# State-space decays of the main block: differences of running sums, spread by DMA, in place of a product with a mask

### What is the reference?

```python
acs = jnp.cumsum(dtc * a.reshape(SSM_GROUPS, r), axis=2)
diff = acs[:, :, :, None] - acs[:, :, None, :]
causal = jnp.tril(jnp.ones((CHUNK, CHUNK), dtype=bool))[None, None, :, :, None, None]
lmat = jnp.exp(jnp.where(causal, diff, -jnp.inf))
cb = jnp.einsum('bclgn,bcsgn->bclsg', cc, bc)
y_diag = jnp.einsum('bclsgr,bcsgrp->bclgrp', cb[..., None] * lmat, xdt)
```

### What does the change do?

The running sums of da over the main block's tokens (one row of 128 for each head) stand in PSUM already, from `S_er`. They are now copied to `c_row`, written to DRAM, and read back with each group's eight rows (4 KB) spread over all 128 partitions, into `diff[g]`: 512 KB for each group, the first two groups behind tile `U_POST + 30`, the others behind tile `U_POST + 39`. One more small product in `S_e0` gives the same sums with the tokens on the partitions (`cum_tok`). GpSimd subtracts them, and adds `after`, which is 0 where s <= l and -1e30 elsewhere. ScalarE takes exp from `diff[g]` in place of PSUM. The masked products of `S_da` on TensorE are gone.

```diff
                 if q == FIRST_TILE[U_POST + 18]:
                     sp.wait_ge(S("e_row"), 1)
-                    sp.dma_start(scratch, e_row[0:HEADS, :]).then_inc(S("e_out"), 16)
+                    sp.dma_start(scratch[0], e_row[0:HEADS, :]).then_inc(S("e_out"), 16)
+                    sp.dma_start(scratch[1], c_row[0:HEADS, :]).then_inc(S("e_out"), 16)
...
+                for b in range(2):
+                    if q == FIRST_TILE[U_POST + (30, 39)[b]]:
+                        sp.wait_ge(S("hs_ps" if b else "xr_lo"), 1)
+                        for g in (2 * b, 2 * b + 1):
+                            rows = scratch[1][g * HG:(g + 1) * HG, :].rearrange("h n -> (h n)")
+                            sp.dma_start(diff[g][:, :], rows.unsqueeze(0).to_broadcast([P, HG * P])).then_inc(S("sums_in"), 16)
...
+                    pe.matmul(PS[:, 5, 5 * HEADS:6 * HEADS], c_("tri", P), da1, start=True, stop=True)
...
-                elif kind == "S_da":
-                    g, = arg
-                    pe.wait_ge(S("r1"), g + 1)
-                    if g:
-                        pe.wait_ge(S("da_exp"), g)
-                    else:
-                        pe.wait_ge(S("xdt1"), 1)
-                    for i, r in enumerate((r1h[g % 2], r1l[g % 2])):
-                        for z in range(2):
-                            last = pe.matmul(PS[:, 4 + z, :], aft_r[:, :], r[:, z * 512:(z + 1) * 512], start=i == 0, stop=i == 1)
-                    last.then_inc(S("da_ps"), 1)
...
-                    A_(aft_r[:, :], c_("aft", P), ACT.Copy)
...
+                    A_(c_row[0:HEADS, :], PS[0:HEADS, 4, SM:SM + P], ACT.Copy)
                     A_(e_row[0:HEADS, :], PS[0:HEADS, 4, 0:SM + P], ACT.Exp).then_inc(S("e_row"), 1)
...
+                    A_(cum_tok[:, :], PS[:, 5, 5 * HEADS:6 * HEADS], ACT.Copy)
...
-                    act.wait_ge(S("da_ps"), g + 1)
+                    act.wait_ge(S("diff"), g + 1)
                     if g >= 2:
                         act.wait_ge(S("db_ps"), g - 1)
-                    A_(lm[g % 2][:, :], flat(4, 2), ACT.Exp).then_inc(S("da_exp"), 1)
+                    A_(lm[g % 2][:, :], diff[g][:, :], ACT.Exp).then_inc(S("da_exp"), 1)
...
-                    for r, d in ((r1h[g % 2], da_h), (r1l[g % 2], da_l)):
-                        ins = TT(by_head(r[:, :], HG), d[:, g * HG:(g + 1) * HG].unsqueeze(2).to_broadcast([P, HG, P]),
-                                 c_("tri", P).unsqueeze(1).to_broadcast([P, HG, P]), ALU.mult)
-                    ins.then_inc(S("r1"), 1)
+                    pool.wait_ge(S("sums_in"), (g // 2 + 1) * 2 * 16)
+                    pool.wait_ge(S("e0_act"), 1)
+                    heads = cum_tok[:, g * HG:(g + 1) * HG].unsqueeze(2).to_broadcast([P, HG, P])
+                    d = by_head(diff[g][:, :], HG)
+                    TT(d, d, heads, ALU.subtract).then_inc(S("diff_own"), 1)
+                    pool.wait_ge(S("diff_own"), g + 1)
+                    TT(d, d, after[:, :].unsqueeze(1).to_broadcast([P, HG, P]), ALU.add).then_inc(S("diff"), 1)
...
-                    own.do(nc.vector.tensor_copy(da_h[:, :].bitcast(F32R), da_tok[:, HEADS:2 * HEADS]))
-                    TT(da_l[:, :], da_tok[:, HEADS:2 * HEADS], da_h[:, :], ALU.subtract)
+                    TSC(after[:, :], c_("tri", P), 1.0, FAR_BELOW, ALU.subtract, ALU.mult)
```

More of the change, by code:

```diff
@@ L67 @@
 WARM = 12
+FAR_BELOW = 1e30
 TAB = {}
@@ L403, in build @@
         xr0 = take("xr0", INNER, F32R)
-        r1h, r1l = ([at(f"{n}{b}", HG * P, at_ + i * HG * P * 4, F32R) for b, at_ in enumerate((where["r1"], where["xr0"]))]
-                    for i, n in enumerate(("r1h", "r1l")))
+        diff = [at(f"diff{g}", HG * P, where["r1" if g < 2 else "xr0"] + (g % 2) * HG * P * 4) for g in range(GROUPS)]
         x_rep, b_rep = at("x_rep", XJ * SR, where["yc_op"]), at("b_rep", GROUPS * SR, where["yc_op"] + XJ * SR * 4)
         assert XJ * SR + GROUPS * SR <= 2 * KD * M and where["wo_op"] == where["yc_op"] + KD * M * 4
-        aft_r, aft0_r, da_h, da_l = take("aft_r", P, F32R), take("aft0_r", SB, F32R), take("da_h", HEADS), take("da_l", HEADS)
+        aft0_r = take("aft0_r", SB, F32R)
         da0_r = take("da0_r", HEADS)
@@ L414, in build @@
         e_small, ea = take("e_small", XJ * SM), take("ea", 3 * HEADS)
-        e_row = take("e_row", SM + P)
+        e_row, c_row, cum_tok, after = take("e_row", SM + P), take("c_row", P), take("cum_tok", HEADS), take("after", P)
         dec0, dec1 = take("dec0", HEADS), take("dec1", HEADS)
@@ L557, in heads_of @@
             def heads_of(hh, lo, hi):
-                rows = scratch[:, lo:hi].rearrange("(j r) n -> r j n", r=2)[hh]
+                rows = scratch[0][:, lo:hi].rearrange("(j r) n -> r j n", r=2)[hh]
                 return rows.unsqueeze(0).to_broadcast([64, XJ, hi - lo])
@@ L581, in _ @@
                     sp.wait_ge(S("e_row"), 1)
-                    sp.dma_start(scratch, e_row[0:HEADS, :]).then_inc(S("e_out"), 16)
+                    sp.dma_start(scratch[0], e_row[0:HEADS, :]).then_inc(S("e_out"), 16)
+                    sp.dma_start(scratch[1], c_row[0:HEADS, :]).then_inc(S("e_out"), 16)
                 if q == FIRST_TILE[U_POST + 20]:
-                    sp.wait_ge(S("e_out"), 16)
+                    sp.wait_ge(S("e_out"), 2 * 16)
                     for hh in range(2):
                         sp.dma_start(by_head(e_small[64 * hh:64 * hh + 64, :], XJ), heads_of(hh, 0, SM)).then_inc(S("e0_in"), 16)
+                for b in range(2):
[4 more added lines that the diff above has]
+                            sp.dma_start(diff[g][:, :], rows.unsqueeze(0).to_broadcast([P, HG * P])).then_inc(S("sums_in"), 16)
                 if q == FIRST_TILE[U_POST + 34]:
@@ L884, in _ @@
                     pe.wait_ge(S("g_sum"), g + 1)
-                    pe.wait_ge(S("da_exp"), GROUPS)
+                    pe.wait_ge(S("xdt1"), 1)
                     if g >= 2:
@@ L1849 @@
     nc = bacc.Bacc("TRN2", target_bir_lowering=False, num_devices=NCORES)
-    scratch = nc.dram_tensor("e_rows", (HEADS, SM + P), F32, kind="Internal").ap()
+    scratch = [nc.dram_tensor("e_rows", (HEADS, SM + P), F32, kind="Internal").ap(), nc.dram_tensor("c_rows", (HEADS, P), F32, kind="Internal").ap()]
     A = {n: nc.dram_tensor(f"in_{n}", x.shape, F32, kind="ExternalInput").ap() for n, x in arrays[0].items()}
```

### What did one profiled run look like?

One profiled execution on the slowest core, in us unless ns is written; L12 is line 12 of the kernel. 1 busy time (PEld: TensorE's weight loads), 2 busy tenths in 40 slices (PEclk: granted clock), 3 DMA queues, 4 the chain that ended last, 5 costly groups with the idle time before them and its releaser, 6 DMA issues.

```text
span 746.6 us, 13671 instructions; the slowest of 8 cores (743.9 to 746.6 us)
## 1 busy us (share of the span) xinstructions
PE 734.6 (98%) x5469; PEld 725.2 (97%) x5469; DVE 424.3 (57%) x949; ACT 255.4 (34%) x456; POOL 158.7 (21%) x248
## 2 busy tenths in 40 slices
PE   8999999999999999999999999999999999999996
PEld 8999999999999999999999999999899999999996
DVE  4146973357978778788785213356712455653135
ACT  2333343365333333323324353255500333231032
POOL 1000110022533423324303015263000022220000
PEclk9999999999999999999999999999999999999998
DMA  8999891010010111110128776895677799888862
GB/s 243 326 313 319 261 291 59 29 58 29 30 57 29 32 54 29 43 44 29 56 71 237 174 209 182 247 300 173 205 239 233 224 325 315 270 257 250 285 205 106
DMA packets 41710, 127.63 MB, mean 171 GB/s; under 512 B 6544, under 2 KB 10416, under 8 KB 41520
## 3 DMA queue, kind: packets, MB, share of 16 engines
q1 hardware_dynamic: 40928, 124.95, 54.6%
q10 hardware_dynamic: 720, 1.82, 0.9%
HBM read 123.62 MB, written 3.13 MB: 170 GB/s over the span
## 4 chain that ended last, share of the span: by engine, by line
PE 93%; DVE 3%; ACT 1%; DMA 1%; issue 1%; SPq 0%; DVEq 0%; ACTq 0%
PE PS L675 53%; PE PS L642 29%; PE PS L767 3%; PE PS L758 2%; DMA w_raw<-in_w 1%; DVE conv L1353 1%; PE PS L692 1%; PE PS L873 1%; PE PS L870 1%; PE PS L860 0%; PE PS L801 0%; PE PS L844 0%; PE PS L843 0%; DVE yb_op L1691 0%; PE PS L835 0%
## 5 line engine op out<-in xcount | busy, mean ns | idle before, releaser
L675 PE MATMUL PS<-nf,w_raw 128*128 128x146 f32 (+3 forms) x1280 | 170.6, 293 | 0.0
L675 PEld LDWEIGHTS PS<-nf,w_raw 128*128 128x128 f32 x1280 | 166.6, 190 | 1.0 <-issue 0.5
L642 PE MATMUL PS<-p_hi,w_hi 128*128 128x348 f32 x504 | 110.7, 328 | 0.0
L1202 POOL COPY pre<-tab 128x3 f32<-128x3 f32 x24 | 71.6, 2985 | 169.2 <-DVE conv L1353 124.8
L642 PE MATMUL PS<-p_hi,w_lo 128*128 128x348 f32 x480 | 102.5, 322 | 0.0
L642 PE MATMUL PS<-p_lo,w_hi 128*128 128x348 f32 x480 | 102.3, 321 | 0.0
L675 PE MATMUL PS<-gh,w_raw 128*128 128x146 f32 (+1 forms) x736 | 92.0, 287 | 0.0
L675 PEld LDWEIGHTS PS<-gh,w_raw 128*128 128x128 f32 x736 | 91.8, 189 | 0.0
L1353 DVE SCALAR_TENSOR_TENSOR conv<-pre,tab,conv 128x522 f32<-128x522 f32 (+1 forms) x132 | 86.9, 721 | 5.5 <-ACT conv L1069 4.5
L642 PEld LDWEIGHTS PS<-p_hi,w_hi 128*128 128x128 f32 x504 | 83.6, 188 | 0.1
L642 PEld LDWEIGHTS PS<-p_lo,w_hi 128*128 128x128 f32 x480 | 81.1, 188 | 0.0
(11 more groups left out here) (289 smaller groups left out, 895.4 us busy)
## 6 DMA issues: line engine op xcount, KB each, us to landing
w_raw<-in_w SPq DMA_DIRECT2D x212, 512.0 KB, 5.5
xp<-in_xp SPq DMA_DIRECT2D x8, 449.0 KB, 14.6
w_raw<-in_w SPq DMA_DIRECT2D x8, 384.0 KB, 4.4
h_str<-in_hs ACTq DMA_DIRECT2D x1, 1024.0 KB, 9.2
e_main<-e_rows SPq DMA_DIRECT2D x2, 512.0 KB, 10.7
out_ssm<-h_str SPq DMA_DIRECT2D x4, 256.0 KB, 7.9
w_raw<-in_w SPq DMA_DIRECT2D x8, 128.0 KB, 2.8
out_ssm<-h_win SPq DMA_DIRECT2D x4, 256.0 KB, 9.4
```

Of the source, the lines that this page charges most:

```text
L642: last = pe.matmul(slot_p(n)[:, c, :], w, chunk(t, k, W, c * WC, (c + 1) * WC), start=k == 0 and z == 0, stop=k == KD - 1 and z == len(pai ...
L675: last = pe.matmul(slot(n), w_raw[q % NR][:, kk * P:(kk + 1) * P], operand(n, k), start=k == 0, stop=k == nk_all - 1)
L1202: pool.tensor_copy(pre[ci % 2][:, 0:XH], tab[:, TAB["st_xbc"] + ch * XH:TAB["st_xbc"] + (ch + 1) * XH]).then_inc(S("pre_st"), 1)
```

### How fast was the old version?

| | |
|---|---|
| median time | 748.63 us |
| the profiled execution's own time | 748.63 us |
| its span, slowest core (all cores) | 746.6 us (743.9 to 746.6) |
| granted TensorE clock of the cores | 0.994 to 0.999 |
| TensorE matmul busy | 734.6 us (98%), 5469 instructions |
| VectorE busy | 424.3 us (57%) |
| ScalarE busy | 255.4 us (34%) |
| GpSimd busy | 158.7 us (21%) |
| share of TensorE in the chain that ended last | 93% |
| DMA | 127.63 MB, mean 171 GB/s |

### Faster or slower?

The kernel needs nearly the same time, 0.44% less.

The changed kernel takes 745.72 us (median of 6 runs, 744.82 to 746.29) against 749.09 us for the kernel before (median of 6, 748.22 to 749.34): 3.37 us less, ratio 0.9956 with a 95% interval of 0.9946 to 0.9967. Two single executions of the experiments, of 869.62 us (products put back) and 849.85 us (transfers doubled), in which the cores of one die ran at a granted clock of 0.81 to 0.84, are left out of all comparisons.

The account below looks back on a forecast made before the run. The prediction took TensorE to bound the kernel where the change acts: 3.71 us of masked products removed and 0.34 us for one product added made -3.4 us, that is 745.2 us, with a range of 743.8 to 747.9.

Parts of the forecast that it names:

- The four sets of masked products: Masked products of S_da on TensorE: removing them takes 0.93, 0.92, 0.93 and 0.93 us off the chain, together 3.71 us.
- The added product: One new 128 x 32 product in S_e0 on TensorE, priced at 0.34 us from its neighbour of the same shape.
- The sum: TensorE's removed products, 3.71 us, against one added product, 0.34 us: -3.4 us, giving 745.2 us.
- GpSimd's passes: Two passes of unchanged size per group, beside the path; may begin earlier, no longer waiting for TensorE's products.
- The last stretch on VectorE: Before the second mixer's output product: leaves TensorE almost no slack, but starts from the last S_db and moves forward with it.
- The semaphores awaited: xr_lo and hs_ps, awaited by SyncE for the spread transfers, should already be set when SyncE arrives.
- The ring of 8 weight tiles: Weight queue feeding TensorE: 8 tiles cover 15.9 us, a tile lands in 6.3 us, leaving about 9.6 us of slack.
- e_main: Pair of 512 KB DRAM transfers, landing in 10.7 us without a TensorE wait; the spread transfers should be cheaper.
- the way to the other side: Spread as slow as e_main or slower, weight tiles over 5 us late: about 751 us; chance of slower 0.08.

### Why was the prediction right, and where it was not?

The main cause of the result: TensorE bounds this stretch without a gap, and the change takes 3.7 us of products from it. With four sets of products of the same cost put back alone, at 0.94, 0.93, 0.93 and 0.93 us in the chain, the kernel took 749.01 us again, 1.0007 (0.9998 to 1.0016) of the kernel before, for 0.9950 without them.

- *The four sets of masked products leave the chain, 3.71 us.* Right. The stretch from the S_x1 transposes to the last S_db (the products that use the decays) shrank from 38.30 to 34.59 us, 3.71 us, and every other stretch of the chain stayed within 0.1 us, but for the one with the added product.
- *The added product costs 0.34 us.* Mis-sized: it took 0.22 us. The row that I took as its measure was that of another product of the same shape in the same step, which in the changed kernel again took 0.34 us; why the added one is shorter is not shown. The sum was -3.4 us; by the chain it is -3.71 + 0.22 = -3.5 us. The measured medians differ by 3.37 us, and on the chip of the experiments by 3.73 us, so the times alone could not tell the two sums apart.
- *The forecast of 745.2 us.* It came out at 745.72 us. The forecast started from 748.63 us, the median of the first three runs of the kernel before; with all six this median is 749.09 us, which accounts for the half microsecond.
- *GpSimd's passes lie beside the path and may begin earlier.* Beside the path, yes: with the spread transfers left out GpSimd did 7 us of its work earlier, and the time stayed. Earlier in the changed kernel, hardly. Only the second group began clearly sooner, by 2.1 us. Before the third GpSimd stood 13.7 us for the spread rows, where it had stood 12.9 us for the mask products, and the last pass ended at 497.1 us, for 496.7 us before. The passes that add the mask took 2.4 to 3.4 us, for 1.9 to 2.9 us of the second passes before, which also cost nothing.
- *The last stretch on VectorE moves forward with the last S_db.* Right: 18.73 us from there to the end of S_hm, for 18.72 us, and the same wait of 0.4 us.
- *The semaphores awaited before each pair of spread transfers are set when SyncE arrives.* Right: both pairs were issued at once, at 450.5 and 472.9 us.
- *The ring of 8 weight tiles has about 9.6 us of slack, and the spread transfers, with rows of 4 KB, are cheaper than the 10.7 us of e_main, an older pair of 512 KB transfers in pieces of 512 bytes.* The conclusion held and the argument did not. The conclusion: with the transfers left out the kernel took 744.43 us, for 744.52 us with them. The argument failed in both terms. The transfers landed in 9.9 us (median), hardly faster than e_main in the same stretch (10.8 us). And the 9.6 us took the median landing of a tile, 6.3 us, over a stretch in which the kernel before already had tiles that landed after 11 to 14 us, behind e_main. The slack that counts is that of the tile with the least of it, on the worst core: the time from its landing until TensorE starts on it. That was 1.3 us before the change. In the changed kernel it was used up on one core in each of two profiled executions, which gave 0.28 and 0.16 us back. With every spread transfer made twice, 2 MB more, tiles took up to 20.1 us, TensorE waited up to 5.9 us on a core, and the kernel took 750.18 to 752.39 us. So the way to the other side that I had named, late weights, had just begun, and that it cost the changed kernel so little was in part luck. I had given it 751 us; it happened to be what the doubled kernel took.

What stays open: what one pair more would cost was not tried. The trace of the doubled kernel says that each pair did harm. On four cores TensorE waited 0.9 to 2.2 us for a tile issued at 460 to 463 us, before the second pair, and on seven cores 2.0 to 3.8 us for the first tile behind the second pair, issued at 472 to 478 us.

### What carries over to other kernels?

Where the trace shows one engine without a gap before and behind a step, time taken from that engine comes off the end one to one, and can be read from the chain of waits before anything is built. When work moves from that engine to the DMA queue that feeds it, look, tile by tile and on every core, at the time from the landing until the engine starts on the tile, and not at the median landing over the stretch: the time stays the same until the last slack is gone, and then each late tile costs its wait and, behind most of the longer ones here, a slow restart of TensorE. A result of "no cost" from such a move says nothing of how near the edge is; a run with the load doubled does.

### What did the runs show of the hardware?

- Spreading one 4 KB row over 128 partitions by a DMA of 512 KB landed about as late as 512 KB of different data in the same queue: 9.9 us to landing (median of four) beside weight tiles at 10.5 us. That all partitions read the same bytes brought no gain that can be seen.
- In the busiest stretch of the changed kernel the DMA engines were busy the whole time. Its windows (columns as above):

```profile
480.00:490.00 10.00, 10.00 (x84) 10.00 (x84) 6.20 (x6) 4.33 (x6) 3.49 (x2) 1.00 1.03 345
490.00:500.00 10.00, 10.00 (x90) 9.68 (x88) 8.01 (x8) 5.40 (x7) 9.51 (x5) 1.00 1.00 347
```

They moved 345 and 347 GB/s at a full share, with all 8 cores loading alike. An estimate from these rows: a core that takes a 512 KB tile each 1.99 us asks for about 263 GB/s, so a backlog of 1 MB goes down by only some 80 GB/s, in about 13 us. That fits how long the second pair is felt. The tiles issued between 482 and 492 us, some 10 us behind it, took 10.7 to 11.6 us to landing, for 7.3 to 7.7 us with the transfers left out. The Trainium skill, DMA: Bandwidth & Descriptors, "Where 436 GB/s comes from", puts the limit of one core's loads from HBM at about 358 GB/s, half of what its stack gives. The trace lies around that: 345 and 347 GB/s here, 3 to 4% below, and 372 GB/s over 6 us of the doubled kernel, 4% above.

- A gap of TensorE of 3.81 us was followed by 6 us at a granted clock of 0.72, 1.86 us on top of the gap. The length of the gap alone did not decide it. In the doubled kernel the clock stayed at 1.00 behind gaps of 2.02 us (core 6), 2.11 us (core 5) and 2.18 us (core 1). Behind another gap of 2.18 us (core 0, which ended at 492.6 us) the rows from 490 to 496 and from 496 to 502 us have 0.83 and 0.89, and behind the gaps of 2.5 to 3.8 us (cores 1, 2, 3, 5 and 7) the clock fell on every core, to 0.72 to 0.86 over a stretch of 6 us.
